# Neighbourhood attention: both heads' probability scaling on VectorE, mask additions alone on GpSimd

## The chip, the cores and the metric

The kernel runs on 1 core of one Trainium2 chip. The metric is the device time of one execution in microseconds, the lower the better. The shown time of the kernel before is the median of three runs.

## What is computed

The whole program is two transformer blocks over 512 latent tokens and 256 context tokens of width 1024, and a mixture of experts, in float32. The change lies in one stage of the first block, the neighbourhood attention over 8 heads of width 64:

```python
s_nb = einsum(q, k_window) * scale          # window of the 8x64 token grid
s_nb = where(mask, s_nb + bias, NEG_INF)    # bias: a table for each head; mask: 16 columns wide
s_cx = einsum(q, k_ctx) * scale             # all 256 context keys
p = softmax(concatenate([s_nb, s_cx], axis=-1))
o = einsum(p[:n_nb], v_window) + einsum(p[n_nb:], v_ctx)
```

The context tokens attend to themselves with the plain softmax attention, `softmax(q k / 8) v`.

## The kernel before, in words

The stage is the class `Neighbourhood` (L2180). It walks through 24 items, `self.its`: 4 pairs of heads (hp), and in each the 6 tiles q of 128 queries. The items are numbered i = 6 hp + q. A latent tile (q = 0 to 3) looks at 2, 3, 3 and 2 blocks of 128 keys and at 2 blocks of context, a context tile (q = 4, 5) at the 2 blocks of context. So one head's row of probabilities is 512, 640, 640, 512, 256 and 256 wide, `tiles(q)` blocks of 128. Both heads of a pair are done in one item.

Each engine has its own program, in the order in which the code lists it, and they meet at semaphores. For item i:

- TensorE makes the scores of both heads (`scores`, L2301) into one of two sets of PSUM banks. It waits for `exp_ready` of item i - 2, which had the same banks.
- VectorE (`largest`, L2374) adds bias plus mask to each head's window (L2383, latent tiles only), takes both heads' negated maxima in one reduction (L2390) and with it raises `max_ready`.
- ScalarE (`exps`, L2426) writes the exponentials of each head into `self.p` and their sums into `self.st`, and raises `exp_ready`.
- VectorE (`weigh`, L2396) takes the reciprocals of both sums (`recip_ready`), then multiplies the first head's row by its reciprocal (L2399, `probs_ready`).
- GpSimd (`gpsimd`, L2284) multiplies the second head's row by its own (`second_probs_ready`). Behind that, for a latent tile of the first three pairs, it adds the mask to the next pair's bias for the same tile (`mask_block`, L2264). It may do so once `max_ready` of item i says that the present bias has been read. The result is 512, 768, 768 or 512 elements wide for q = 0 to 3, both heads together. At q = 4 it issues the load of a later pair's bias (L2253).
- TensorE transposes the probabilities, four blocks of 128 at a time (`turn`, L2328). These chunks are 2, 3, 3, 2, 1 and 1 for the six tiles, and all of them go through one PSUM bank, bank 6. So each chunk waits for ScalarE's copy of the chunk before it (`turned_taken`). Ahead of chunk 0 it waits for both heads' probabilities.
- ScalarE copies each chunk to SBUF (L2438).
- TensorE multiplies with the values (`out`, L2343, in two parts, into bank 7), and ScalarE copies the result (L2446, L2448).

The programs interleave the items. TensorE's turn of its loop is `turn(i-2, 0)`, first part of `out(i-3)`, `turn(i-2, 1)`, `scores(i+1)`, `turn(i-2, 2)`, second part of `out(i-3)`. VectorE's is `largest(i)`, `weigh(i-1)`. ScalarE's is `out(i-4)`, the copy of chunk (i-2, 0), `exps(i)`, the copies of chunks (i-2, 1) and (i-2, 2). During the first pair VectorE also does the last step of the spatial gating (L2116, L2119), whose products TensorE makes after the first two scores. The next stage begins with an `ada` product (L308) and the output projection (L754).

Of the kernel before, what the change touches and what calls it, by code (L numbers as in the profile page):

```python
# [23 lines left out]
ALU = mybir.AluOpType  # L24
# [3 lines left out]
P = 128  # L28
# [163 lines left out]
class Stage:  # L192
# [8 lines left out]
    def tensor(self, pe): pass  # L201
    def vector(self, dve): pass
    def scalar(self, act): pass
    def gpsimd(self, pool): pass
# [1975 lines left out]
class Neighbourhood(Stage):  # L2180
# [98 lines left out]
    def gpsimd(self, pool):  # L2279
        k = self.k  # L2280
        for i, (hp, q) in enumerate(self.its):
            pool.wait_ge(k.sig("recip_ready").sem, self.r_rdy + i + 1)
            p = self.p[:, i % 3, 1, 0:self.tiles(q) * P]
            pool.tensor_scalar(p, p, self.st[:, i % 8, 5:6], None, ALU.mult).then_inc(k.sig("second_probs_ready").sem, 1)  # L2284
            if q < LTT and hp < 3:
                self.mask_block(pool, hp + 1, q)
            if q == LTT and hp + 2 < 4:
                self.load(pool, hp + 2)

    def tensor(self, pe):  # L2290
        k = self.k
        n = len(self.its)

        def scores(i):
            hp, q = self.its[i]
            w = self.width(q)
            if i >= 2:
                pe.wait_ge(k.sig("exp_ready").sem, self.e_rdy + i - 1)

            def part(e, lo, hi, at):  # L2300
                return pe.matmul(self.scores_of(i, e)[:, at:at + hi - lo],  # L2301
                                 lhsT=self.QK[e * 64:e * 64 + 64, hp, q * P:(q + 1) * P],
                                 rhs=self.QK[e * 64:e * 64 + 64, 4 + hp, lo:hi], start=True, stop=True)

            if w == 0:
                part(0, T, N, 0)
                part(1, T, N, 0).then_inc(k.sig("scores_ready").sem, 1)
                return
            lo, hi = self.blocks(q)
            part(0, T, N, w).then_inc(k.sig("context_scored").sem, 1)  # L2310
            part(0, lo * P, hi * P, 0)
            part(1, lo * P, hi * P, L)
            pe.wait_ge(k.sig("context_scored").sem, self.cx + LTT * hp + q + 1)
            part(1, T, N, 0).then_inc(k.sig("scores_ready").sem, 1)

        def turn(i, c):
            hp, q = self.its[i]
            if c >= len(self.chunks[i]):
                return
            if c == 0:  # L2320
                pe.wait_ge(k.sig("probs_ready").sem, self.p_rdy + i + 1)
                pe.wait_ge(k.sig("second_probs_ready").sem, self.p2_rdy + i + 1)
            m = self.chunk0[i] + c
            if m >= 1:
                pe.wait_ge(k.sig("turned_taken").sem, self.t_tak + m)
            nt = self.tiles(q)
            for s, j in enumerate(self.chunks[i][c]):
                mm = pe.transpose(k.ps[:, 6, s * P:(s + 1) * P], self.p[:, i % 3, j // nt, (j % nt) * P:(j % nt + 1) * P],  # L2328
                                  k.c("ident"))
            mm.then_inc(k.sig("turned_ready").sem, 1)  # L2330

        def out(i, part):
            hp, q = self.its[i]
            nt = self.tiles(q)
            cut = (nt + 1) // 2
            if part == 0:
                pe.wait_ge(k.sig("turned_taken").sem, self.t_tak + self.chunk0[i + 1])
                if i >= 1:
                    pe.wait_ge(k.sig("heads_taken").sem, self.o_tak + i)
            for j in range(0, cut) if part == 0 else range(cut, nt):  # L2340
                for e in range(2):
                    h, t = 2 * hp + e, self.keys(q, e)[j]
                    mm = pe.matmul(k.ps[e * 64:e * 64 + 64, 7, 0:P], lhsT=self.V[:, t, h * 64:(h + 1) * 64],  # L2343
                                   rhs=self.pt[:, i % 2, (e * nt + j) * P:(e * nt + j + 1) * P],
                                   start=j == 0, stop=j == nt - 1)
            if part == 1:
                mm.then_inc(k.sig("heads_ready").sem, 1)

        scores(0)
        scores(1)  # L2350
        self.spatial.products(pe)
        for i in range(n + 3):
            if i == 2:
                pe.wait_ge(k.sig("mixed_taken").sem, self.spatial.used + NTT - 1)
                k.run_on(pe, 8, 6 + NTT % 2, P)
                self.spatial.left(pe)
            if 2 <= i < n + 2:
                turn(i - 2, 0)
            if i >= 3:
                out(i - 3, 0)  # L2360
            if 2 <= i < n + 2:
                turn(i - 2, 1)
            if 1 <= i and i + 1 < n:
                scores(i + 1)
            if 2 <= i < n + 2:
                turn(i - 2, 2)
            if i >= 3:
                out(i - 3, 1)

    def vector(self, dve):  # L2370
        k = self.k
        n = len(self.its)

        def largest(i):  # L2374
            hp, q = self.its[i]
            w, st = self.width(q), self.st[:, i % 8, :]
            dve.wait_ge(k.sig("scores_ready").sem, self.s_rdy + i + 1)
            o = (i % 2) * 3
            if w:
                dve.wait_ge(k.sig("bias_masked").sem, self.masked + LTT * hp + q + 1)  # L2380
                for e in range(2):
                    s = self.scores_of(i, e)[:, (0, L)[e]:(w, L + w)[e]]
                    a = dve.tensor_tensor(s, s, self.bm[q][:, e, :], ALU.add)  # L2383
                a.then_inc(k.dve.count(), 1)
                dve.wait_ge(k.dve.sem, k.dve.value())
                both = k.ps.rearrange("p a b -> p (a b)")[:, o * 512 + 512 - w:o * 512 + 1024 + w]\
                    .rearrange("p (a b) -> p a b", a=2)
            else:
                both = k.ps[:, o + 1:o + 3, 0:L]
            dve.tensor_reduce(st[:, 0:2], both, AX.X, ALU.max, negate=True).then_inc(k.sig("max_ready").sem, 1)  # L2390

        def weigh(i):
            hp, q = self.its[i]
            st = self.st[:, i % 8, :]
            dve.wait_ge(k.sig("exp_ready").sem, self.e_rdy + i + 1)
            dve.reciprocal(st[:, 4:6], st[:, 2:4]).then_inc(k.sig("recip_ready").sem, 1)  # L2396
            dve.wait_ge(k.sig("recip_ready").sem, self.r_rdy + i + 1)
            p = self.p[:, i % 3, 0, 0:self.tiles(q) * P]
            dve.tensor_scalar(p, p, st[:, 4:5], None, ALU.mult).then_inc(k.sig("probs_ready").sem, 1)  # L2399

        largest(0)
        for t in range(3):
            self.spatial.gate(dve, t)
        weigh(0)
        self.spatial.gate(dve, 3)
        largest(1)
        for t in range(4, NTT):
            self.spatial.gate(dve, t)
        for i in range(2, n + 1):
            if i < n:  # L2410
                largest(i)
            weigh(i - 1)
# [2566 lines left out]
```

## Time and profile before

| | us |
|---|---|
| median of 3 runs (2 others: 3932.72, 3935.16) | 3934.15 |
| the profiled execution, its own time | 3930.43 |
| span of the profiled execution, first to last instruction | 3928.6 |
| TensorE busy in it | 3727.6 (95%) |
| VectorE busy | 1844.5 (47%) |
| GpSimd busy | 903.2 (23%) |
| mean granted TensorE clock | 0.988 |
| the stage of the change, first scores to the next stage's first product | 256.4 to 362.9 |

The profiled execution is 3.7 us shorter than the median of the runs. The profile is read by its timeline: each line is one run of instructions of one engine, with its start, its duration and the source line. Where a queue is idle ahead of an instruction, the line ends in the idle time and in what ended it. Starts overlap ends by some 0.1 us on the same engine, since an instruction is issued while the one before it drains.

### The profile page before, as it was taken

How to read it: one execution, taken by the hardware profiler on the slowest of the kernel's cores; microseconds unless marked ns; L12 is line 12 of the kernel's file. 1: busy time of each engine (PE TensorE's matmuls, PEld its weight loads, DVE VectorE, ACT ScalarE, POOL GpSimd, SP SyncE). 2: the span in 40 equal slices, each digit the busy share in tenths (PEclk: the TensorE clock that was granted, in tenths of full speed). 3: DMA queues.
4: the chain of work that ended last, by engine and by line, in shares of the span. 5: the costliest groups of instructions: out<-in, count | busy, mean ns of one | idle time of the engine just before them, and what ended most of it. 6: DMA issues, size and time to landing. Idle time of an engine off the chain costs nothing. (4 is left out here: it accounts for less than half of the span.)

```text
span 3928.6 us, 41113 instructions
## 1 busy us (share of the span) xinstructions
PE 3727.6 (95%) x14852; PEld 2388.0 (61%) x14852; DVE 1844.5 (47%) x2946; ACT 847.3 (22%) x1785; POOL 903.2 (23%) x1266
## 2 busy tenths in 40 slices
PE   7998999999999999999999999999999999999994
PEld 4545765555685557567888756666587754444442
DVE  4233575663454345457673655665577441111115
ACT  2124310000131111021010424545410221111111
POOL 1024133220010010004420014200000135555555
PEclk9999999999999999999999999999999999999997
DMA  5211111123121111722222217711144148999985
GB/s 217 103 70 64 59 54 53 64 75 131 46 78 43 59 46 43 272 103 75 86 94 83 84 40 285 283 33 38 49 156 165 58 192 344 404 392 396 376 337 206
DMA packets 145193, 565.44 MB, mean 144 GB/s; under 512 B 20750, under 2 KB 42382, under 8 KB 128416
## 3 DMA queue, kind: packets, MB, share of 16 engines
q0 software_dynamic: 56400, 314.29, 20.2%
q1 hardware_dynamic: 69312, 215.20, 15.7%
q10 hardware_dynamic: 19344, 34.08, 2.4%
q8 instruction: 91, 1.49, 0.2%
q14 instruction: 46, 0.38, 0.0%
HBM read 531.83 MB, written 82.84 MB: 156 GB/s over the span
## 5 line engine op out<-in xcount | busy, mean ns | idle before, releaser
L1588 PE MATMUL ps<-arena 128*128 128x256 f32 (+1 forms) x2828 | 732.2, 419 | 14.5 <-DVE arena L1670 6.9
L1588 PEld LDWEIGHTS ps<-arena 128*128 128x128 f32 x2828 | 533.2, 190 | 215.0 <-issue 22.0
L1333 PE MATMUL ps<-arena 128*128 128x384 f32 (+1 forms) x2240 | 608.3, 434 | 8.8 <-DVE arena L1459 4.0
L1333 PEld LDWEIGHTS ps<-arena 128*128 128x128 f32 x2240 | 425.2, 190 | 191.8 <-DVE arena L1459 5.9
L941 PE MATMUL ps<-arena 128*128 128x256 f32 x2024 | 442.9, 379 | 5.5 <-DVEq L4787 4.0
L941 PEld LDWEIGHTS ps<-arena 128*128 128x128 f32 x2024 | 382.5, 190 | 62.3 <-DVEq L4787 5.5
L4302 PE MATMUL ps<-arena 128*64 128x512 f32 (+1 forms) x1152 | 384.4, 599 | 13.8 <-DMA arena<-w_gate_up,arena 11.9
L4302 PEld LDWEIGHTS ps<-arena 128*64 128x64 f32 (+1 forms) x1152 | 147.1, 164 | 212.9 <-issue 210.6
L1750 DVE TENSOR_TENSOR arena<-ps,arena 128x256 f32<-128x256 f32 (+1 forms) x280 | 130.0, 467 | 210.5 <-PE ps L1588 206.1
L1959 PE MATMUL ps<-arena 128*128 128x512 f32 x504 | 218.8, 593 | 3.7 <-DVE arena L2026 1.9
L1016 POOL TENSOR_TENSOR arena<-arena 128x256 f32<-128x256 f32 x43 | 42.2, 981 | 761.1 <-ACT arena L1002 698.7
L4413 DVE TENSOR_TENSOR arena<-ps,arena 128x256 f32<-128x256 f32 x54 | 22.9, 425 | 383.6 <-ACT arena L4359 383.6
L1459 DVE TENSOR_TENSOR arena<-ps,arena 128x384 f32<-128x384 f32 (+1 forms) x280 | 132.4, 489 | 141.6 <-PE ps L1333 137.8
L4317 PE MATMUL ps<-arena 128*64 128x512 f32 (+1 forms) x576 | 195.5, 595 | 0.9 <-DVE arena L4427 0.9
L1959 PEld LDWEIGHTS ps<-arena 128*128 128x128 f32 x504 | 94.7, 190 | 126.7 <-issue 122.3
L3335 PE MATMUL ps<-arena 128*128 128x512 f32 (+1 forms) x448 | 154.4, 502 | 0.0
L1412 POOL TENSOR_TENSOR arena<-arena 128x512 f32<-128x512 f32 x40 | 55.4, 1384 | 423.5 <-DMA arena<-ffn_in 348.6
L1386 ACT ACTIVATE arena<-arena 128x768 f32<-128x768 f32 (+1 forms) x44 | 32.5, 739 | 506.1 <-DVE arena L1438 506.1
L4420 DVE COPY arena<-ps 128x512 f32<-128x512 f32 x54 | 37.4, 692 | 190.5 <-PE ps L4317 190.5
L3335 PEld LDWEIGHTS ps<-arena 128*128 128x128 f32 x448 | 84.5, 190 | 67.2 <-issue 62.6
L4317 PEld LDWEIGHTS ps<-arena 128*64 128x64 f32 (+1 forms) x576 | 70.7, 163 | 87.5 <-issue 86.4
L2478 POOL DMA_DIRECT2D arena<-consts x4 | 2.3, 564 | 455.3 <-DVEq L4787 364.5
(458 smaller groups left out, 4984.8 us busy)
## 6 DMA issues: line engine op xcount, KB each, us to landing
y_rows<-arena POOLq DMA_DIRECT2D x12, 4096.0 KB, 72.1
arena<-ffn_in SPq DMA_DIRECT2D x88, 512.0 KB, 3.6
arena<-ada SPq DMA_DIRECT2D x80, 512.0 KB, 5.2
arena<-ada ACTq DMA_DIRECT2D x64, 512.0 KB, 7.1
arena<-ffn_out SPq DMA_DIRECT2D x32, 512.0 KB, 5.2
arena<-ret_qk SPq DMA_DIRECT2D x16, 512.0 KB, 4.1
arena<-ret_v SPq DMA_DIRECT2D x16, 512.0 KB, 3.4
arena<-ret_g SPq DMA_DIRECT2D x16, 512.0 KB, 4.5
```

Of the source, the lines that this page charges most:

```text
L941: mm = pe.matmul(k.ps[:, n % 4, 0:w], lhsT=k.ring[:, u % SLOTS, (c % 8) * P:(c % 8 + 1) * P], rhs=x[:, c, o:o + w], start=c == 0, stop=c = ...
L1016: pool.tensor_tensor(acc, acc, self.sq[:, n % 4, :], ALU.add).then_inc(k.sig("tail_added").sem, 1)
L1333: mm = pe.matmul(k.ps[:, bank, 0:hw], lhsT=a[:, c * P:(c + 1) * P], rhs=b[:, c, :], start=c == 0, stop=c == 3)
L1412: pool.tensor_tensor(s1, a21, a22, ALU.add).then_inc(k.sig("weights_summed").sem, 1)
L1459: dve.tensor_tensor(out, k.ps[:, bank, 0:hw], part, ALU.add).then_inc(k.sig("block_added").sem, 1)
L1588: mm = pe.matmul(k.ps[:, bank, 0:hw], lhsT=a[:, c * P:(c + 1) * P], rhs=b[:, c0 + c, :], start=q == 0 and c == 0, stop=q == self.nc - 1 an ...
L1750: dve.tensor_tensor(out, k.ps[:, bank, 0:hw], part, ALU.add).then_inc(k.sig("block_added").sem, 1)
L1959: mm = pe.matmul(out, lhsT=a[:, c, :], rhs=b[c], start=c == 0, stop=c == 3)
L3335: mm = pe.matmul(self.out(n, s, w), lhsT=k.ring[:, u % SLOTS, c * P:(c + 1) * P], rhs=k.H[:, c, o:o + w], start=c == 0, stop=c == KD - 1)
L4302: mm = pe.matmul(k.ps[lo:hi, self.BANK[j], :], lhsT=m.xT[:, j, c, lo:hi], rhs=m.WG[slot][:, c, :], start=c == 0, stop=c == KD - 1)
L4317: mm = pe.matmul(k.ps[lo:hi, 4 + half, :], lhsT=m.hT[:, j, f * P + lo:f * P + hi], rhs=m.WD[slot][:, f, half * T:(half + 1) * T], start=f ...
L4420: dve.tensor_copy(m.y[:, j, T:2 * T], k.ps[:, 5, :]).then_inc(k.sig("y_taken1").sem, 1)
```

## The change

VectorE's `weigh` now multiplies both heads' rows, the second right behind the first with no wait between them, and raises both semaphores. GpSimd's program no longer waits for `recip_ready` and no longer multiplies. What is left in it are the 12 mask additions, each with its wait for `max_ready`, and the two loads of bias. TensorE waits for the second head's probabilities ahead of the first chunk that holds blocks of the second head: chunk 1 for q = 0 to 3, chunk 0 for q = 4 and 5 (`nt // 4` with nt = 4, 5, 5, 4, 2, 2).

```diff
@@ -2279,9 +2279,6 @@
     def gpsimd(self, pool):
         k = self.k
         for i, (hp, q) in enumerate(self.its):
-            pool.wait_ge(k.sig("recip_ready").sem, self.r_rdy + i + 1)
-            p = self.p[:, i % 3, 1, 0:self.tiles(q) * P]
-            pool.tensor_scalar(p, p, self.st[:, i % 8, 5:6], None, ALU.mult).then_inc(k.sig("second_probs_ready").sem, 1)
             if q < LTT and hp < 3:
                 self.mask_block(pool, hp + 1, q)
             if q == LTT and hp + 2 < 4:
@@ -2319,11 +2316,12 @@
                 return
             if c == 0:
                 pe.wait_ge(k.sig("probs_ready").sem, self.p_rdy + i + 1)
+            nt = self.tiles(q)
+            if c == nt // 4:
                 pe.wait_ge(k.sig("second_probs_ready").sem, self.p2_rdy + i + 1)
             m = self.chunk0[i] + c
             if m >= 1:
                 pe.wait_ge(k.sig("turned_taken").sem, self.t_tak + m)
-            nt = self.tiles(q)
             for s, j in enumerate(self.chunks[i][c]):
                 mm = pe.transpose(k.ps[:, 6, s * P:(s + 1) * P], self.p[:, i % 3, j // nt, (j % nt) * P:(j % nt + 1) * P],
                                   k.c("ident"))
@@ -2397,6 +2395,8 @@
             dve.wait_ge(k.sig("recip_ready").sem, self.r_rdy + i + 1)
             p = self.p[:, i % 3, 0, 0:self.tiles(q) * P]
             dve.tensor_scalar(p, p, st[:, 4:5], None, ALU.mult).then_inc(k.sig("probs_ready").sem, 1)
+            p = self.p[:, i % 3, 1, 0:self.tiles(q) * P]
+            dve.tensor_scalar(p, p, st[:, 5:6], None, ALU.mult).then_inc(k.sig("second_probs_ready").sem, 1)
```

## Rows read from the trace of the kernel before

**Rows 1.** Stretches, pair 2: us, PE PEld DVE ACT POOL busy (count), clock, DMA share, GB/s
```profile
310.00:334.00 24.00, 20.98 (x176) 13.97 (x175) 14.49 (x26) 15.64 (x42) 16.09 (x10) 1.00 0.05 15
```

**Rows 2.** Timeline of PE: start, us, line, operation, [idle before, releaser]
```profile
276.13 0.63 PE L2328 MATMUL ps<-arena 128*128 128x128 f32 x4 [1.78 <-POOL arena L2284]
...
316.73 0.44 PE L2343 MATMUL ps<-arena 128*64 128x128 f32 x4
318.59 0.63 PE L2328 MATMUL ps<-arena 128*128 128x128 f32 x4 [1.42 <-issue]
...
319.89 0.66 PE L2328 MATMUL ps<-arena 128*128 128x128 f32 x4 [0.31 <-ACT arena L2438]
...
322.23 0.66 PE L2328 MATMUL ps<-arena 128*128 128x128 f32 x4
...
324.15 0.70 PE L2301 MATMUL ps<-arena 64*128 64x256 f32 x4
326.00 0.44 PE L2328 MATMUL ps<-arena 128*128 128x128 f32 x2 [1.15 <-ACT arena L2438]
```

**Rows 3.** Timeline of POOL, pair 2: second head's multiply, mask addition
```profile
316.63 1.86 POOL L2284 TENSOR_SCALAR arena<-arena 128x512 f32<-128x512 f32 x1 [2.59 <-DVE arena L2396]
318.46 1.27 POOL L2264 TENSOR_TENSOR arena<-arena 128x512 f32<-128x512 f32 x1
```

**Rows 4.** Timeline of DVE, items 13 and 14 of pair 2
```profile
314.97 1.49 DVE L2390 TENSOR_REDUCE arena<-ps 128x2 f32<-128x1280 f32 x1
316.38 0.15 DVE L2396 RECIPROCAL arena<-arena 128x2 f32<-128x2 f32 x1
316.57 0.49 DVE L2399 TENSOR_SCALAR arena<-arena 128x512 f32<-128x512 f32 x1
316.98 1.02 DVE L2383 TENSOR_TENSOR ps<-ps,arena 128x384 f32<-128x384 f32 x2
318.03 1.49 DVE L2390 TENSOR_REDUCE arena<-ps 128x2 f32<-128x1280 f32 x1
...
319.63 0.56 DVE L2399 TENSOR_SCALAR arena<-arena 128x640 f32<-128x640 f32 x1
```

**Rows 5.** DVE and POOL at once: a multiply behind a running mask addition
```profile
276.00 1.83 POOL L2264 TENSOR_TENSOR arena<-arena 128x768 f32<-128x768 f32 x1
...
276.52 1.66 DVE L2399 TENSOR_SCALAR arena<-arena 128x640 f32<-128x640 f32 x1
```

**Rows 6.** DVE and POOL at once in other stages: who goes first
```profile
3180.94 3.23 POOL L3946 TENSOR_TENSOR arena<-arena 128x512 f32<-128x512 f32 x1 [19.37 <-ACT arena L1102]
...
3180.96 0.94 DVE L4097 TENSOR_TENSOR arena<-arena 128x768 f32<-128x768 f32 x1
...
1800.64 1.64 DVE L1438 SCALAR_TENSOR_TENSOR arena<-arena 128x511 f32<-128x511 f32 x1
1802.20 1.50 DVE L1430 TENSOR_SCALAR arena<-arena 128x512 f32<-128x512 f32 x1
...
1801.81 1.61 POOL L1416 TENSOR_TENSOR arena<-arena 128x512 f32<-128x512 f32 x1
```

**Rows 7.** Timeline of ACT, pair 2: exponentials of item 14, copies behind the exponentials of 14 and 15
```profile
319.74 0.81 ACT L2426 ACTIVATE arena<-ps,arena 128x640 f32<-128x640 f32 x1
...
321.29 0.59 ACT L2438 COPY arena<-ps 128x512 f32<-128x512 f32 x1
...
325.37 0.59 ACT L2438 COPY arena<-ps 128x512 f32<-128x512 f32 x1
```

**Rows 8.** The scores of tile 4 in pairs 1 and 3; busy time at 343.3
```profile
300.78 0.70 PE L2301 MATMUL ps<-arena 64*128 64x256 f32 x4
...
350.30 0.70 PE L2301 MATMUL ps<-arena 64*128 64x256 f32 x4
...
343.30:350.10 6.80, 6.80 (x32) 4.66 (x32) 2.88 (x6) 3.80 (x10) 3.08 (x2) 0.51 0.00 0
```

**Rows 9.** Timeline of PE at the end of the stage
```profile
362.88 1.90 PE L308 MATMUL ps<-arena 128*2 128x512 f32 x16 [0.39 <-ACTq L4787]
```

## The prediction, made before the kernel was run

> **What bounds the kernel now.** I read the stretches first: in 24 us of pair 2 TensorE is busy for 21.0 us, GpSimd for 16.1, ScalarE for 15.6, VectorE for 14.5 [rows 1]. So TensorE sets the pace, and only its idle time, some 3 us a pair, is to be had. Then the timeline of TensorE says where that lies: 1.42 us ahead of the first transposes of item 12 (at 318.59), 0.31 ahead of their second chunk, 1.15 ahead of the last chunk of item 13 (at 326.00) [rows 2]. The first wait has "issue" as its releaser, but its end fits one event: GpSimd's multiply of the second head runs from 316.63 to 318.49 [rows 3], and the transposes begin 0.1 us later. VectorE had the first head done at 317.06 [rows 4]. The other two waits are for ScalarE's copies. The head pair repeats every 23.37 us: the scores of tile 4 stand at 300.78 and 324.15 [rows 8, 2].
>
> So GpSimd costs TensorE 1.78 us in pair 0 and 1.42 in each of the others, 6.0 in all [rows 2]. That is all that the move can save directly.
>
> **The change, part by part.**
>
> *GpSimd.* 24 multiplies go, of 1.86 us for 512 columns [rows 3]. The 12 mask additions stay: 1.27 us for 512 columns, 1.83 for 768 [rows 3, 5]. They were released, in effect, by the multiply ahead of them. Now the maximum of their item releases them. GpSimd reacts 0.10 us after VectorE's event (reciprocal done at 316.53, multiply at 316.63) [rows 4, 3]. So a mask starts 0.1 us after the reduction's end. There VectorE has 0.16 us of reciprocal behind it and starts its multiply 0.11 after the reduction's end (316.46, 316.57) [rows 4]. They now meet every time. The early bias load costs nothing: its data are wanted a pair later.
>
> *VectorE.* 24 multiplies come, at 0.49 us for 512 columns, of which 0.41 is the distance to the next instruction (316.57 to 316.98) [rows 4]; by slope about 0.3 and 0.5 for 256 and 640. Alone that is 2.4 us a pair, of which VectorE idles 9.5 (24 less 14.5) [rows 1], so most of it would be hidden.
>
> *The two at once.* The multiply at 276.52 took 1.66 us, where 640 columns take 0.56 elsewhere [rows 5, 4]. A mask had been running since 276.00 and ended at 277.83. So the multiply did nothing until 0.2 us before the mask's recorded end. Who goes first when both come within 0.02 us? At 3180.94 GpSimd's addition started, 0.02 us later VectorE's; VectorE took its usual 0.94, GpSimd 3.23 [rows 6]. So I expect the first multiply to slip ahead of the mask (the mask starts 0.01 before it). The second multiply has no wait and comes 0.3 to 0.5 us later. The nearest rows are those at 1801.81: GpSimd had asked while VectorE was in one instruction, and VectorE's next, a multiply of 512 columns, took 1.50 us [rows 6]. GpSimd goes between the two. So every second multiply that meets a mask waits for a whole mask. Bounds: nothing (the pair of multiplies keeps its place) and 1.8 us for each of 12. I take 1.0 (512) and 1.5 (768), the mask's time less what the multiply comes later and less 0.2, since the rows at 1801.81 are the nearest.
>
> The Trainium skill, SBUF — State Buffer, "Who interferes with whom", says that VectorE in a two-port mode and GpSimd exclude each other for a whole instruction, and that whoever issues first goes first. By the strict rule the mask, first by 0.01 us, would hold up both multiplies; the rows at 3180.94 speak against that. The sum below would stay the same within 0.2 us, since ScalarE's copy ends last either way.
>
> *Walk through pair 2* (times of before, then of after). Item 12's reduction still ends at 312.78. Its mask delays the second multiply of item 11, so VectorE goes on 0.5 us later, and item 13's reduction ends at 316.98 rather than 316.46. Its mask, 768 wide, starts at 317.07 behind the first multiply, ends at 319.22, and lets the second multiply of item 12 finish at 319.50. Item 14's additions start at 319.41 rather than 316.98 [rows 4], its reduction ends at 321.96 rather than 319.52: 2.4 late. Its mask does the same to item 13: item 15's reduction ends at 326.56, 2.6 late.
>
> TensorE: the first transposes of item 12 start at 317.6 rather than 318.59. But the second chunk waits for the second multiply: 319.5 rather than 319.89. So 1.0 us of the gain shrinks to 0.35. Behind that, ScalarE's program has the exponentials of item 14 ahead of the copy of this chunk. They wait for the reduction: 322.0 rather than 319.74 [rows 7]. The copy runs 1.55 us later, 323.55 to 324.14 rather than 321.29 to 321.88, and item 13's transposes wait for it, since all chunks use one bank: 324.2 rather than 322.23 [rows 2]. In the same way the copy at 325.37 [rows 7] moves to 327.95, and the transposes at 326.00 [rows 2] to 328.6. That is 2.6 us late. What follows (tiles 4 and 5, no masks) runs at TensorE's own pace, and the 2.6 us remain.
>
> Pair 1 is the same: +2.6. Pair 0 has besides the gating's VectorE steps with two SBUF operands, which the first masks hold up by 0.4 and 1.1; the same walk gives +2.8. Pair 3 has no masks: the 1.42 goes, but the second multiply makes item 20's reduction 0.4 late, ScalarE's copy behind it too, and of 1.42 us about 0.5 is left: -0.5. The moved wait of tiles 0 to 3 is in these walks; the rest of TensorE's work is unchanged. Sum: 2.8 + 2.6 + 2.6 - 0.5 = **+7.5 us**. The next stage starts on TensorE 0.4 us after the last engine's end [rows 9] and takes the shift as it is.
>
> *Clock.* TensorE ran at 1.2 GHz from 343.3 to 350.1, after the wait of 1.42 us and a short one [rows 8]. Tile 4's scores in pair 3 stand at 350.30, 26.15 after those of pair 2, not 23.37: 2.8 us. After the change pair 3 has shorter waits, so this may vanish (-2.8). Pairs 0 to 2 each get two waits of 2.2 and 1.8 us close together, longer than any in them before. I take one fall in each at 1.0 us, most of it under waits for ScalarE: +3.0. Bounds: 0 and 3 x 2.8. Net 0.2 us.
>
> Total +7.7, rounded to +8. The profiled execution (3930.43, span 3928.6) would become 3938; it stands 3.7 below the median, and against 3934.15 I say **3942**. 0.2% of this kernel, about what a measurement can tell from no change, is 7.9 us. So the forecast lies on that edge.
>
> **The rivals.**
>
> 1. *VectorE keeps its place* (0.15). The two multiplies follow each other without a wait; if GpSimd can't get between them, the mask waits 0.9 us and nobody needs it for a pair. Then all four pairs behave as pair 3: 4 x -0.5, and the clock's 2.8: 3934.15 - 4.8 = 3929. It decides if the second multiply takes 0.5 us each time. For it: no two multiplies in a row meet GpSimd in the trace. Against: the row at 1802.20 and its like. This is the case on the other side, not slower.
> 2. *The clock falls in full* (0.15). Each masked pair loses 2.8 us at 1.2 GHz and pair 3 keeps its own: 7.5 + 8.4 = +16, 3950. For it: the waits get longer. Against: in the slow stretch TensorE must be what is late, and there it often waits.
> 3. *The masks are half hidden* (0.10). If ScalarE's copies come in time in one of the two places, a pair loses about 1 us: +3, 3937.
> 4. *The forecast* (0.60): 3938 to 3946.
>
> **How the numbers follow.** Slower by over 0.2%: half of the forecast, 0.30, all of rival 2, 0.15: 0.45. Faster by over 0.2%: only if rival 1 meets a larger gain, up to the 6.0 of GpSimd and 2.8 of the clock: 0.04. Within 0.2%: 0.51. The range takes in rival 2's lower part, rival 3, and the upper end of rival 1: 3931 to 3950.
>
> **What would show it.** The second multiply: 12 of 24 take 1.3 to 2.1 us, the others 0.35 to 0.56; the first multiplies are all short. L2264: 12 additions, each 0.2 to 0.5 us longer than alone, starting 0.1 us after a reduction. TensorE's first transposes of item 12 no longer wait, those of item 13 wait 2.2 us and the last chunk of item 13 1.8 us. Pairs 0 to 2 take 26.0 us, pair 3 22.9 at full clock. It is wrong if the second multiplies are short, or if they are long and the pairs still take 23.4 us: then ScalarE's copy is not what ends last.

## The result, and the profile of the changed kernel

| kernel | median of its runs, us (n) | lowest to highest | ratio to before, 95% interval |
|---|---|---|---|
| before | 3934.15 (9) | 3929.73 to 3938.13 | |
| changed | 3943.27 (9) | 3936.35 to 3950.79 | 1.0023 [1.0015, 1.0032] |

The changed kernel is 9.1 us slower. The interval lies above 1, but its lower end is inside the 0.2% that the prediction set as the edge. The forecast, 3942.0, is 1.3 us from the median, inside its range of 3931 to 3950.

The profiled execution of the changed kernel took 3943.27 us, with a span of 3941.4, which is 12.8 above the one of before. To see where they come from I cut the span at two events that both kernels have: VectorE's first addition of bias plus mask, and TensorE's first product of the next stage [rows 9].

| stretch | before | changed | difference |
|---|---|---|---|
| up to that first addition | 257.97 | 256.76 | -1.2 |
| the head loop, to the next stage | 104.91 | 114.47 | **+9.6** |
| the rest | 3565.7 | 3570.2 | +4.5 |

Neither outer stretch has an instruction that the change touches. In the profiled executions of the kernels below the rest took between 3563.8 and 3576.9, so its length scatters by several microseconds from one execution to the next. All that follows therefore compares the head loop, with the medians beside it.

The page of the changed kernel, its head: GpSimd's busy time fell from 903.2 to 858.6, VectorE's rose by 17.8 (from 1844.5), where 24 short multiplies, eight each of 0.35, 0.49 and 0.56 us, make 11.2.

```profile
span 3941.4 us, 41130 instructions
PE 3739.2 (95%) x14852; PEld 2396.2 (61%) x14852; DVE 1862.3 (47%) x2970; ACT 846.8 (21%) x1785; POOL 858.6 (22%) x1242
```

**VectorE**, its timeline in pair 2 (start, us, line, operation); it answers to [rows 4]. L2397 is the first head's multiply, L2399 the second's.

```profile
318.44 1.23 DVE L2388 TENSOR_REDUCE arena<-ps 128x2 f32<-128x1024 f32 x1
...
319.77 1.47 DVE L2397 TENSOR_SCALAR arena<-arena 128x256 f32<-128x256 f32 x1
321.16 0.34 DVE L2399 TENSOR_SCALAR arena<-arena 128x256 f32<-128x256 f32 x1
...
322.48 1.49 DVE L2388 TENSOR_REDUCE arena<-ps 128x2 f32<-128x1280 f32 x1
...
324.08 2.06 DVE L2397 TENSOR_SCALAR arena<-arena 128x512 f32<-128x512 f32 x1
326.05 0.48 DVE L2399 TENSOR_SCALAR arena<-arena 128x512 f32<-128x512 f32 x1
...
327.50 1.49 DVE L2388 TENSOR_REDUCE arena<-ps 128x2 f32<-128x1280 f32 x1
...
329.10 2.12 DVE L2397 TENSOR_SCALAR arena<-arena 128x640 f32<-128x640 f32 x1
```

The timeline of GpSimd in the same pair; it answers to [rows 3]. Only the mask additions are left.

```profile
319.82 1.27 POOL L2264 TENSOR_TENSOR arena<-arena 128x512 f32<-128x512 f32 x1 [11.38 <-DVE arena L2388]
324.05 1.81 POOL L2264 TENSOR_TENSOR arena<-arena 128x768 f32<-128x768 f32 x1 [2.96 <-DVE arena L2388]
329.07 1.80 POOL L2264 TENSOR_TENSOR arena<-arena 128x768 f32<-128x768 f32 x1 [3.22 <-DVE arena L2388]
```

Read the two together. The mask starts at 324.05, the multiply at 324.08, and this multiply of 512 columns takes 2.06 us instead of 0.49. The mask ends at 325.86, and the multiply 0.28 later. The *first* multiply is held, and the second, at 0.48, is not. Over all items the source views of the two lines say the same: the first multiply goes up to 2129 ns, the second never beyond 548.

```profile
L2397 DVE TENSOR_SCALAR arena<-arena x24: 354/523/2129, 263.5 to 366.5; 128x512 f32<-128x512 f32 x8, 128x640 f32<-128x640 f32 x8, 128x256 f32<-128x256 f32 x8
L2399 DVE TENSOR_SCALAR arena<-arena x24: 343/481/548, 263.9 to 366.8; 128x512 f32<-128x512 f32 x8, 128x640 f32<-128x640 f32 x8, 128x256 f32<-128x256 f32 x8
```

Of the 12 masks, 10 hold a first multiply (1.46 to 1.47, 2.06, 2.12 to 2.13 and 1.59 us for the four items of a pair). The other two fall into pair 0's gating steps, of which two take 1.24 and 1.81 us instead of 0.69. In pair 3, without masks, all are short. The kernel before had such holds as well, but smaller: 7 of its 24 multiplies were longer than usual, by 3.8 us together, where in the changed kernel the 10 come to 13.2. From 319.58 to 335.78 VectorE has no idle time, so in the masked half of this pair it is VectorE that sets the pace.

**TensorE**, its timeline in pair 2; it answers to [rows 2]. The transposes of item 12 stand at 326.19 (first chunk) and 327.61.

```profile
326.19 0.66 PE L2326 MATMUL ps<-arena 128*128 128x128 f32 x4 [1.84 <-DVE arena L2397]
...
327.61 1.08 PE L2326 MATMUL ps<-arena 128*128 128x128 f32 x4 [0.40 <-ACT arena L2438]
328.63 2.50 PE L2298 MATMUL ps<-arena 64*128 64x256 f32 x8
...
331.68 1.12 PE L2326 MATMUL ps<-arena 128*128 128x128 f32 x4
...
334.83 1.23 PE L2298 MATMUL ps<-arena 64*128 64x256 f32 x4
```

Ahead of item 12's transposes, where TensorE had waited 1.42 us for GpSimd [rows 2], it now waits 1.84 for VectorE's held multiply. From 327.61 on the same matmuls take nearly twice as long: 1.08 to 1.12 us where four transposes took 0.63. The stretches (columns as in [rows 1]) show that TensorE ran at 1.2 GHz there, a granted clock of 0.50. The first and third are set a little late: their 0.53 is 1.2 GHz with 0.6 us at full clock at the end, and by finer windows the falls run from 300.0 to 310.2 and from 327.3 to 337.6. The second stretch is the window of [rows 1]; in it pair 2 stands 6.9 us later than before. The last lies in pair 3, at 2.4 GHz, where before had its fall [rows 8].

```profile
300.70:310.90 10.20, 10.20 (x50) 6.56 (x50) 9.61 (x14) 5.56 (x14) 3.56 (x3) 0.53 0.13 40
310.00:334.00 24.00, 21.46 (x163) 14.48 (x160) 18.23 (x29) 13.83 (x38) 5.18 (x4) 0.86 0.02 8
328.00:338.20 10.20, 10.20 (x50) 6.28 (x48) 9.33 (x14) 5.55 (x14) 3.08 (x2) 0.53 0.01 2
345.00:355.00 10.00, 9.27 (x78) 6.25 (x75) 9.39 (x18) 6.46 (x17) 0.00 (x0) 1.00 0.00 0
```

VectorE's busy time in the second window is 18.2 us against 14.5 [rows 1], and GpSimd's fell by 10.9. Tile 4's scores, the marker of a pair, stand at these places (timeline of TensorE; they answer to [rows 8], the one of pair 2 is quoted above):

```profile
278.74 0.70 PE L2298 MATMUL ps<-arena 64*128 64x256 f32 x4
...
307.81 1.23 PE L2298 MATMUL ps<-arena 64*128 64x256 f32 x4
...
358.23 0.70 PE L2298 MATMUL ps<-arena 64*128 64x256 f32 x4
...
371.23 1.90 PE L308 MATMUL ps<-arena 128*2 128x512 f32 x16 [0.39 <-ACTq L4787]
```

So pair 1 to 2 takes 27.02 us (23.37 before), pair 2 to 3 takes 23.40 (26.15 before).

Is it the collisions or the slower clock that costs this time? Pair 0 tells, since the changed kernel's first fall comes only at 282.9. Its last chunk of item 1 (timeline of TensorE):

```profile
281.10 0.44 PE L2326 MATMUL ps<-arena 128*128 128x128 f32 x2 [1.66 <-ACT arena L2438]
```

and the same chunk before:

```profile
279.26 0.44 PE L2328 MATMUL ps<-arena 128*128 128x128 f32 x2 [0.54 <-ACT arena L2438]
```

From the first addition of bias plus mask this is 24.34 us against 21.29: the change costs 3.05 us in pair 0, all of it at 2.4 GHz. So the collisions cost time without the clock; what the falls add in the later pairs comes on top.

**ScalarE**, its timeline; it answers to [rows 7]: the exponentials of item 14, and the copy of item 12's second chunk behind them.

```profile
329.03 0.80 ACT L2426 ACTIVATE arena<-ps,arena 128x640 f32<-128x640 f32 x1 [1.56 <-DVE arena L2388]
...
330.58 0.58 ACT L2438 COPY arena<-ps 128x512 f32<-128x512 f32 x1
```

### The profile page after: what moved, and what is told of

Read it like the earlier page. It is cut to its first block and busy times, and to the rows that moved or that the text cites. A ratio compares the mean times of both kernels' runs of the same rounds, so it can differ in the third digit from the quotient of the medians.

```text
span 3941.4 us, 41130 instructions
## 1 busy us (share of the span) xinstructions
PE 3739.2 (95%) x14852; PEld 2396.2 (61%) x14852; DVE 1862.3 (47%) x2970; ACT 846.8 (21%) x1785; POOL 858.6 (22%) x1242
## 5 line engine op out<-in xcount | busy, mean ns | idle before, releaser
L1588 PE MATMUL ps<-arena 128*128 128x256 f32 (+1 forms) x2828 | 732.3, 419 | 13.7 <-DVE arena L1670 5.2
L1245 DVE TENSOR_TENSOR arena<-arena 128x1024 f32<-128x1024 f32 (+3 forms) x56 | 84.8, 1529 | 44.7 <-ACTq L4787 43.0
```

Of the source, the lines that this page charges most:

```text
L1245: dve.tensor_tensor(out[:, at], x[:, at], y[:, at], ALU.subtract).then_inc(k.sig("halves_made").sem, 1)
L1588: mm = pe.matmul(k.ps[:, bank, 0:hw], lhsT=a[:, c * P:(c + 1) * P], rhs=b[:, c0 + c, :], start=q == 0 and c == 0, stop=q == self.nc - 1 an ...
```

## The experiments

The theory: masks and multiplies, released by events 0.1 us apart, meet in every masked item, each collision delays VectorE by nearly a whole mask, and TensorE is late by that. The rivals: the two extra multiplies as such make VectorE late; the moved wait does harm; ScalarE's copy behind the exponentials is the one late thing. I shall call the head loop's length "the stage" (104.91 before, 114.47 changed), measured in each kernel's profiled execution. The expectations of e1, e5, e6 and e7 count it from TensorE's first scores instead: in that measure before has 106.5, changed 116.0 (they say 115.5), e1 104.8, e5 129.7, e6 103.1 and e7 104.6.

| kernel | median, us (n) | ratio to before, 95% | stage, us | pair 1 to 2, us | of the stage at 1.2 GHz, us |
|---|---|---|---|---|---|
| e1_late_masks | 3931.11 (11) | 0.9992 [0.9982, 1.0001] | 103.21 | 22.73 | 3.4 |
| e2_wait_only | 3930.40 (10) | 0.9977 [0.9968, 0.9986] | 100.13 | 22.40 | 0 |
| e3_multiplies_only | 3943.29 (11) | 1.0014 [1.0005, 1.0023] | 113.17 | 28.64 | 17.0 |
| e4_mask_at_reciprocal | 3943.93 (11) | 1.0016 [1.0007, 1.0025] | 112.82 | 26.44 | 17.0 |
| e5_masks_twice | 3956.66 (5) | 1.0052 [1.0034, 1.0070] | 128.16 | 32.81 | 40.9 |
| e6_no_masks | 3932.25 (10) | 0.9996 [0.9982, 1.0010] | 101.53 | 22.74 | 0 |
| e7_late_masks_wait_at_0 | 3932.87 (12) | 0.9993 [0.9982, 1.0004] | 103.01 | 22.74 | 3.4 |
| e8_change_copy_first | 3939.35 (12) | 1.0017 [1.0008, 1.0025] | 112.37 | 26.52 | 17.0 |
| e9_wait_only_copy_first | 3927.60 (12) | 0.9987 [0.9977, 0.9997] | 99.93 | 22.34 | 0 |

The last column is added up from the granted clock in windows of 0.3 us; before has 6.8 there, changed 23.8. So the stages differ by the clock too, and a difference of 1 or 2 us between two of them says little on anything else.

The kernel before had medians of 3935.94 beside e1 to e4, 3936.10 beside e5 to e7, 3930.91 beside e8 and e9, so medians of different groups are not compared. A ratio and the quotient of its two medians differ by up to 0.1% (e2: 0.9977 and 0.9986), which is a measure of how fine one may read.

### Masks released after both multiplies (e1)

The changed kernel, plus one wait on GpSimd ahead of the mask:

```
             if q < LTT and hp < 3:
+                pool.wait_ge(k.sig("second_probs_ready").sem, self.p2_rdy + i + 1)
                 self.mask_block(pool, hp + 1, q)
```

> The changed kernel, with each mask addition of item i held until VectorE's second multiply of item i is done. The port theory (a mask released by the maximum runs in front of VectorE's multiplies): all 24 first multiplies take 0.35 to 0.56 us again, the masks fall beside additions and reductions on PSUM, all pairs take 23.0 to 23.4 us as pair 3 of the changed kernel does, the stage takes 104 to 106 us (before 106.5, after the change 115.5), and the kernel 3929 to 3933 us, below both. The rival, that VectorE's longer program itself is what costs: the stage stays over 112 us and the kernel near 3942.

VectorE's timeline, at the item that answers to 324.08 above:

```profile
315.46 0.49 DVE L2398 TENSOR_SCALAR arena<-arena 128x512 f32<-128x512 f32 x1
315.86 0.48 DVE L2400 TENSOR_SCALAR arena<-arena 128x512 f32<-128x512 f32 x1
```

GpSimd's timeline: the mask comes behind them.

```profile
316.43 1.27 POOL L2264 TENSOR_TENSOR arena<-arena 128x512 f32<-128x512 f32 x1 [11.73 <-DVE arena L2400]
```

TensorE's timeline: a pair is 22.73 us, and what is left are waits for ScalarE.

```profile
300.35 0.70 PE L2299 MATMUL ps<-arena 64*128 64x256 f32 x4
...
321.12 0.63 PE L2327 MATMUL ps<-arena 128*128 128x128 f32 x4 [0.91 <-ACT arena L2439]
...
323.08 0.70 PE L2299 MATMUL ps<-arena 64*128 64x256 f32 x4
```

One semaphore wait, with the same work on the same engines, takes 11.3 us off the stage, the price of 20 us less at 1.2 GHz included. The multiplies as such are no burden: the rival that VectorE becomes late by their number falls. The ratio is within 0.2% of before.

### No masks at all (e6)

```
-            if q < LTT and hp < 3:
-                self.mask_block(pool, hp + 1, q)
```

It leaves out part of the computation: the masks of pairs 1 to 3 are not added, and VectorE uses pair 0's masked bias for them (its two waits for the bias are fitted to that).

> The changed kernel without the mask additions for pairs 1 to 3; they use the biased mask of pair 0, so the scores of those pairs have the wrong heads' bias. GpSimd has nothing left in the stage but two loads. Port theory: the same as with late masks, stage 103 to 104.5 us, kernel 3928 to 3932: the late masks cost nothing, and the whole loss of the change hangs on these 12 additions. If anything else slows the changed kernel: over 3936.

The pair takes 22.74 us, as with late masks (22.73). So late masks cost nothing from pair 1 on; the 1.7 us between the two stages lie ahead of tile 4's scores of pair 1 (44.75 and 43.06 us from the first addition of bias plus mask). There, in e1's pair 0, one first multiply is still held, 1.47 us, since the mask of the item before it is running, and e1's only fall of the clock lies there (3.4 us), where e6 has none. Beside the changed kernel, e6 also gives the price of the masks at 2.4 GHz in both: its last chunk of item 1 starts at 277.47, 21.50 us from the first addition of bias plus mask, where the changed kernel has 24.34.

### Masks done twice (e5)

```
+        if hp >= 1:
+            pool.tensor_tensor(self.bm[q], self.raw[:, hp % 2, :, lo:lo + w],
+                               self.mask[q].unsqueeze(1).to_broadcast([P, 2, w]), ALU.add)\
+                .then_inc(k.sig("mask_repeated").sem, 1)
+            pool.wait_ge(k.sig("mask_repeated").sem, self.repeated + LTT * (hp - 1) + q + 1)
```

> The changed kernel with each of the 12 mask additions made twice, the second 0.1 us behind the first. It doubles the suspected cost. Port theory: the first multiply waits for the first addition as now, the second multiply for the repeated one, 1.0 us (512) or 1.5 us (768) more on VectorE at 12 places; a masked pair takes 3 to 5 us more than in the changed kernel, the stage 124 to 131 us rather than 115.5, the kernel 3952 to 3959. If the additions only cost where they happen to stand in front of the first multiply: second multiplies stay at 0.35 to 0.56 us and the kernel near 3943.

VectorE's timeline: now both multiplies of 256 columns are held.

```profile
327.88 1.47 DVE L2403 TENSOR_SCALAR arena<-arena 128x256 f32<-128x256 f32 x1
329.27 1.43 DVE L2405 TENSOR_SCALAR arena<-arena 128x256 f32<-128x256 f32 x1
```

GpSimd's timeline: the mask and its repetition, each of which holds one of them.

```profile
327.93 1.27 POOL L2266 TENSOR_TENSOR arena<-arena 128x512 f32<-128x512 f32 x1 [11.50 <-DVE arena L2394]
329.28 1.27 POOL L2270 TENSOR_TENSOR arena<-arena 128x512 f32<-128x512 f32 x1
```

The stage grows by 13.7 us over the changed kernel, though GpSimd is the least busy engine in it (39.5 us of 128.2). Cost follows the number of collisions; how much of the 13.7 is the clock's, with 17 us more at 1.2 GHz, isn't separated.

### Only one half of the change (e3, e2)

e3 is the changed kernel with the second head awaited at the first chunk again:

```
-            if c == nt // 4:
+            if c == 0:
```

> The changed kernel with the wait for the second head back at chunk 0, so the multiplies alone are moved. The port theory: the first transposes wait 0.4 us longer for the second multiply, in the same places in which they already wait 1.8 us; that comes to 0.3 to 0.5 us in each of 7 waits at most: 3943 to 3947. If the moved wait carries a gain of its own that is larger, it is slower than 3948; if it carries a loss, it falls below 3940.

TensorE's timeline shows VectorE's second multiply as releaser at 302.16; the first chunk at 324.87 waited for the held first one too.

```profile
302.16 0.63 PE L2326 MATMUL ps<-arena 128*128 128x128 f32 x4 [1.45 <-DVE arena L2399]
...
304.51 1.23 PE L2298 MATMUL ps<-arena 64*128 64x256 f32 x4
...
324.87 0.63 PE L2326 MATMUL ps<-arena 128*128 128x128 f32 x4 [2.28 <-DVE arena L2397]
```

The stage is 113.17, 1.3 below the changed kernel, with 6.8 us less at 1.2 GHz; the ratios (1.0014 and 1.0023) have overlapping intervals. The moved multiplies alone bring the loss, and with them the moved wait shows neither harm nor gain.

e2 is the other half: the kernel before, with only the wait moved.

```
+            nt = self.tiles(q)
+            if c == nt // 4:
                 pe.wait_ge(k.sig("second_probs_ready").sem, self.p2_rdy + i + 1)
```

> The kernel before, with only the wait for the second head moved to the first chunk that holds it. GpSimd still multiplies. Walked through as in the prediction: item 12's first transposes start some 1.3 us earlier, the second chunk waits for GpSimd's 318.5, scores of item 15 come 0.9 us earlier, but ScalarE's copy behind the exponentials of item 14 ends last and leaves 0.2 to 0.6 us a pair: kernel 3931 to 3934. If the moved wait were what slows the change, this kernel would be slower than before, over 3938.

TensorE's timeline: in front of item 12's transposes (315.71) there is no wait for GpSimd any more.

```profile
298.16 0.70 PE L2301 MATMUL ps<-arena 64*128 64x256 f32 x4
...
315.71 0.63 PE L2329 MATMUL ps<-arena 128*128 128x128 f32 x4
...
318.60 0.63 PE L2329 MATMUL ps<-arena 128*128 128x128 f32 x4 [0.52 <-ACT arena L2439]
...
320.56 0.70 PE L2301 MATMUL ps<-arena 64*128 64x256 f32 x4
```

The stretches of its head loop: TensorE's clock stays at 2.4 GHz in all 100 us, though GpSimd is three times as busy as in e1.

```profile
256.00:356.00 100.00, 87.33 (x790) 60.20 (x786) 67.09 (x116) 63.51 (x169) 59.23 (x38) 1.00 0.07 27
```

This is the one part that gains: the stage is 4.8 us shorter. Tile 4's scores say where. The pairs take 22.35, 22.40 and 22.39 us, against 22.76, 23.37 and 26.15. Of these 5.1 us, some 2.8 (26.15 less 23.37) go with before's fall of the clock in pair 3, which is absent. The gain per pair, 1.0 in the later ones, is larger than I had expected of it.

### The moved wait with late masks (e7)

e1 with `if c == 0:` as in e3.

> The kernel with late masks and both multiplies on VectorE, with the wait for the second head back at chunk 0. It tells what the moved wait is worth once nothing collides. Both multiplies end 0.4 us apart, so the first transposes of tiles 0 to 3 would start 0.4 us later, and the copy behind the exponentials ends last anyway: 0 to 0.3 us a pair, stage 104.0 to 105.2, kernel 3930 to 3934. If the moved wait is worth as much as in the kernel with GpSimd's multiply, 1.0 us a pair: stage 108, kernel 3935 or more.

103.01 against 103.21, and 22.74 a pair against 22.73. Where VectorE does both multiplies back to back, the second is ready 0.4 us after the first, and it no longer matters where it is awaited. So the two parts of the change don't add up: each takes the other's reason away.

### Who goes first, by a later mask (e4)

The changed kernel, with the mask held until the reciprocal:

```
+                if i >= 1:
+                    pool.wait_ge(k.sig("recip_ready").sem, self.r_rdy + i)
                 self.mask_block(pool, hp + 1, q)
```

> The changed kernel with each mask of item i >= 1 held until the reciprocal of item i - 1 as well, so that GpSimd asks 0.06 us after VectorE's first multiply has started, as in the kernel before. It tests the step of the prediction that GpSimd gets between two multiplies in a row. If it does: first multiplies 0.35 to 0.56 us, second ones 1.3 to 2.1 us at 11 places, and the kernel as slow as the changed one, 3940 to 3946. If the two multiplies stay together: both short, masks start late or run 0.8 us longer, the kernel near the one with late masks, 3929 to 3934.

VectorE's timeline has both outcomes, one after the other:

```profile
292.90 0.36 DVE L2399 TENSOR_SCALAR arena<-arena 128x256 f32<-128x256 f32 x1
293.17 1.36 DVE L2401 TENSOR_SCALAR arena<-arena 128x256 f32<-128x256 f32 x1
...
297.10 2.13 DVE L2399 TENSOR_SCALAR arena<-arena 128x512 f32<-128x512 f32 x1
299.15 0.47 DVE L2401 TENSOR_SCALAR arena<-arena 128x512 f32<-128x512 f32 x1
```

GpSimd's timeline, the two masks:

```profile
292.97 1.41 POOL L2264 TENSOR_TENSOR arena<-arena 128x512 f32<-128x512 f32 x1 [11.86 <-DVE arena L2396]
297.15 1.80 POOL L2264 TENSOR_TENSOR arena<-arena 128x768 f32<-128x768 f32 x1 [2.77 <-DVE arena L2396]
```

With the multiply 0.07 us ahead it goes through, the mask is 0.14 longer, and the second multiply pays, 1.36 us. With it 0.05 ahead it is held for the mask's whole time. Only two items came out the first way (the other is at 319.07), where I had expected it of 11; in the others the first multiply is held as in the changed kernel, and the time is that of the changed kernel. Waiting until VectorE is nearly there is thus no cure; only a release behind both multiplies (e1) is.

### ScalarE's copy ahead of the exponentials (e8, e9)

In ScalarE's loop the second chunk's copy of item i-2 moves ahead of the exponentials of item i, on the changed kernel (e8) and on e2 (e9):

```
+            if 2 <= i < n + 2:
+                turn(i - 2, 1)
...
-                turn(i - 2, 1)
```

> The changed kernel with ScalarE's copy of chunk (i-2, 1) put ahead of the exponentials of item i. The prediction names this copy as what ends last in a masked pair. If it alone does: the 2.0 to 2.6 us of a masked pair shrink to under 1, stage 108 to 110 us rather than 114.5, kernel 3935 to 3939. If VectorE's own chain (masks ahead of its multiplies, in the profile ending at the same time as that copy) does as well: stage 113 to 116, kernel 3941 to 3945. I expect the second.

> The kernel with the moved wait alone (GpSimd multiplies), with the same copy put first. In its profile TensorE waits 0.5, 0.2 and 0.5 us a pair for such copies. If these are set by the order on ScalarE: stage 96 to 99 us rather than 100.1, kernel 3926 to 3930, the fastest so far. If the exponentials then come too late for the multiplies and the next scores: 100 or more, no gain.

e8's timeline of TensorE, item 12's transposes:

```profile
324.12 0.67 PE L2326 MATMUL ps<-arena 128*128 128x128 f32 x4 [1.84 <-DVE arena L2397]
...
325.56 0.66 PE L2326 MATMUL ps<-arena 128*128 128x128 f32 x2
```

The wait of 1.84 us for L2397 stands as it was, only the one for ScalarE behind it is gone. The stage is 112.37, 2.1 below the changed kernel with 6.8 us less at 1.2 GHz, and still slower than before (1.0017). It came out between the two cases that I had written down (108 to 110, or 113 to 116), much nearer the second. So the copy is not the sole late thing: VectorE's held multiply is as late by itself. e9 missed what I expected: 99.93 where e2 has 100.13. Its two waits ahead of tile 4's neighbours (0.52 and 0.53) went, others of 0.67 and 0.25 came. By their ratios e9 (0.9987) and e2 (0.9977) can't be told apart.

## Why the prediction was right, and where its steps were wrong

**The bound.** Right. TensorE's idle time was the only thing to gain, and the moved head was late for TensorE by VectorE's collisions. e1 and e6 show it from one side, e5 from the other.

**The meeting.** Right that the masks, released by the reduction, now start together with the multiplies: 0.08 us after the reduction's end, at 324.05. Wrong was the step "the first multiply slips ahead of the mask". In the changed kernel it never does: at 324.08 and 329.10 it comes 0.03 us behind the mask and is held, and even at 319.77, recorded 0.05 ahead of the mask, it is held for 1.47 us. I had argued from a single pair of rows with other operations [rows 6]. The Trainium skill, SBUF — State Buffer, "Who interferes with whom", has the strict rule: whoever issues first keeps the other out for its whole instruction. The trace agrees with it where the mask's start is recorded first (324.05 and 324.08, held for 2.06 us). At 319.77 the held multiply is recorded 0.05 us ahead, so the recorded starts are too coarse to show who asked first. "GpSimd goes between the two" is true of the other outcome, which e4 shows at 293.17.

**Its price.** It was 1.0 and 1.5 us for a second multiply. Measured on the first, less the usual duration of its width, it is 1.1 (256 columns), 1.6 (512), 1.6 and 1.0 (640). The masks were to be 0.2 to 0.5 us longer; they were not (1.27 and 1.81, as in [rows 3, 5]). The end of the chain of the two came out the same, as the text had said it would.

**The walk.** From the end of item 12's reduction (312.78 and 319.67) the next ones end 4.3, 9.3 and 13.9 us later. Before it was 3.7, 6.7 and 11.2 (item 15's reduction ended at 323.99). So they are late by 0.6, 2.6 and 2.7; forecast were 0.5, 2.4 and 2.6. ScalarE's exponentials of item 14 and the copy behind them came 2.4 us late (329.03 and 330.58, counted from the same point), forecast 2.25. What failed is "the first transposes of item 12 start at 317.6": they wait 1.84 us, and stand 0.7 later than before instead of 1.0 earlier, because the first head is the one that is held. It made no difference to the sum, since what follows decides: item 13's transposes (331.68) are 2.6 us late, forecast 2.0. But "ScalarE's copy ends last" was too narrow; e8 takes the copy out of the way and gets back 2.1 of 9.6, the clock's part included.

**The clock.** The forecast was one short fall a masked pair at 1.0 us and none in pair 3. Pair 3 indeed ran at 2.4 GHz where before had fallen (345 to 355), and pair 1 to 2 grew by 3.65 us against a forecast of 3.6. But the falls are longer than I had them: 3.4 us at 282.9, then 10.2 us each at 300.0 and 327.3. Each begins 0.8 to 1.8 us behind a wait of TensorE of 1.7 to 1.8 us (ending at 281.10, 299.18 and 326.19). How much of a pair's time they cost by themselves the runs tell only roughly. Pair 1 to 2 had 6.7 us at 1.2 GHz in e4 and took 26.44, in the changed kernel 9.9 and 27.02: 0.6 us for 3.2 more. Before's pair 3 lost 2.8 us with 6.8. And e3 has one masked pair nearly without a fall: its tile 4's scores of pair 0 stand at 279.12 (pair 1's at 304.51, above).

```profile
279.12 0.74 PE L2298 MATMUL ps<-arena 64*128 64x256 f32 x4
```

That is 25.39 us with 1.6 at 1.2 GHz, 2.6 above before's 22.76 in the same place; its next pair, with 11.6, took 28.64. So 10 us more at 1.2 GHz went with 3.3 us.

**The sum**, cut at tile 4's scores:

| | forecast | measured |
|---|---|---|
| pairs 0 and 1 | 5.4 and clock 2.0 | +8.2 |
| to pair 2 | 2.6 and clock 1.0 | +3.65 |
| to pair 3 | -0.5 and clock -2.8 | -2.75 |
| to the next stage | 0 | +0.4 |
| | +7.7 | +9.6 |

The first row is from the first addition of bias plus mask to tile 4's scores of pair 1: 51.05 us (256.76 to 307.81) less 42.81 (257.97 to 300.78). The forecast is 1.9 us short for the stage: 0.8 in pairs 0 and 1, where the clock was down for 11.2 us up to that cut, 0.6 in pair 3, in whose first 2.7 us it still was, and 0.4 at the end. The walk's price came out where the clock was up: pair 0 is 3.05 late at its last chunk of item 1, forecast 2.8, and e3's pair is 2.6 late, forecast 2.6 (of the kernel with both changes). So most of what is missing in the sum is the clock's net 0.2 us. How much of the changed kernel's 9.6 the clock took is an estimate: less the walks' 7.5 to 7.8, some 2 us net. It is inferred, since no run here has the collisions without the falls.

The stage's 9.6 agree with the 9.1 between the medians. Against them the forecast had 7.7.

**The chances.** The likeliest case came, 1.3 us from its number (some of that nearness is luck, as the sum was 1.9 us short for the stage), and 0.51 for "within 0.2%" against 0.45 for "slower" was about as even as the interval lies around that edge. Rival 1 needed short second multiplies and free first ones; its 3929 is about where e1 came out (3931.11), in which the masks are out of the way. Rival 2 had the clock falling in full; pairs 0 and 1 came some way towards it.

## What to carry to other kernels

When work moves off an engine, look at what it used to hold back. GpSimd's multiplies had kept its mask additions 1.9 us behind VectorE's event; without them the masks were released within 0.1 us of the start of a VectorE multiply in 10 of 12 cases, and held each of these multiplies for 1.0 to 1.6 us. Order what shares a resource explicitly: one wait that lets the background work start behind the critical work was worth 11 us of stage here, the clock's part included. And test the halves of a change alone: here one, moving a wait to where its data are read, gains by itself (0.9977 [0.9968, 0.9986]), and the other gives back more.

## What the runs showed of the hardware that was not expected

- A multiply on VectorE recorded 0.05 us ahead of GpSimd's addition is still held for its whole time (319.77 and 319.82; in e4 297.10 and 297.15); 0.07 us ahead it goes through (292.90 and 292.97). In the kernel before, a multiply recorded 0.06 us ahead of GpSimd's own multiply also went through (316.57 and 316.63, 0.49 us [rows 3, 4]). A start in the trace is not yet a grant.
- When VectorE has two multiplies in a row, GpSimd's waiting addition gets in between: 1.36 us at 293.17 in e4, and in e5 each of two additions held one (1.47 and 1.43).
- Where GpSimd's addition comes first, the waiting VectorE doesn't slow it (1.27 and 1.81 us, as in [rows 3, 5]); VectorE alone pays.
- TensorE's clock was down for 23.8 us of the changed kernel's stage (granted clock 0.50 from 300.0 to 310.2 and from 327.3 to 337.6, 3.4 us at 282.9), against 6.8 before and none in e6, which has the same multiplies and no masks.
